# Weaving the scatter of one expert pair into the gate and up matmuls of the next

## Chip, core and metric

The kernel runs on one core of one Trainium2 chip. The metric is the device time of one execution in microseconds (us), as the median of several runs. The five engines of the core run their own instruction streams and meet through semaphores: TensorE (PE in the profile; its weight loads are listed apart as PEld), VectorE (DVE), ScalarE (ACT), GpSimd (POOL) and SyncE (SP), which here only issues DMAs.

## What is computed

Two layers of a hybrid encoder over 512 tokens of width 1024. Each layer is a token mixer, a cross-attention into 256 memory tokens, and a mixture of experts (MoE); only the MoE matters here:

```python
def hierarchical_moe(x, ...):            # 32 experts, top 2 of 8 in the best of 4 groups
    ...
    xs = x_pad[slot_tok].reshape(n_blocks, MOE_BLOCK, d)
    def expert_block(args):
        xb, e = args
        return (jax.nn.silu(xb @ w_gate[e]) * (xb @ w_up[e])) @ w_down[e]
    ys = lax.map(expert_block, (xs, block_eid)).reshape(n_slots, d)
    y = jnp.zeros((n_tok + 1, d), f32).at[slot_tok].add(ys.astype(f32) * slot_w[:, None])[:n_tok]
```

`w_gate` and `w_up` are 1024 x 512 per expert, `w_down` is 512 x 1024, all in float32.

## The kernel before

The program is a list of stages (even mixer, cross-attention, MoE, odd mixer, cross-attention, MoE, store). The class `Moe` is the MoE of one layer. It takes the experts two at a time: 16 pairs per layer, 64 token slots for each expert, so the two experts of a pair fill 128 rows. Everything below is the order in which the instructions are written; each engine works its own stream in order, and semaphores held in `PairSignals` join the streams. `g` counts pairs over both layers.

On PE, one pass of `body` for pair g (line 981) is:

- `gate_up` (L824): 32 matmuls into bank 2 for the gate, then 32 into bank 3 for up (L837). Each has 64 stationary columns (the slots of one expert), and those of the two experts, `e` = 0 and 1, go to the two halves of the bank's rows. First it waits for the gathered tokens (`x_stored`), the emptied banks (`turn_stored`, `hT_stored`) and the weights.
- `scatter` (L860) of pair g-1: eight steps. Step j multiplies a 128 x 128 block of `turned` (the slot-to-token matrix of pair g-1) with the two parts of `y` (high and low, L867 and L868) into bank 6 or 7. Before the first step PE waits for `turn_stored` and for `y_low`, the semaphore that says that DVE has stored the low parts; before step j it waits for `sc_added`, which says that the bank it will write has been emptied, that is, that the sum of step j-2 is done.
- `turn` (L800): transposes the slot matrix of pair g (L807, L811), after waiting for `gated` and for `hid`, the gated hidden rows of pair g. `turn_hidden` (L815) transposes these rows (L820).
- `gather` (L786) of pair g+1: 96 bfloat16 matmuls (L796).
- `down` (L844) of pair g: 32 matmuls (L856), again of 64 stationary columns, into banks 4 and 5.

DVE's `body` (L1177) is: `choose` for g+1 (L766), `hidden` for g (L883, the product of SiLU(gate) and up, which raises `hid`), `add_scattered` for g-1 (L894, eight sums of 128 x 512 from bank 6 or 7 into `h`), `weigh` (L781, L784) and `store_gathered` (L875) for g+1, and `rest_of_down` for g (L932, which makes the low part of `y` out of banks 4 and 5 and raises `y_low`). ACT does `silu` (L900), `store_turned` (L907, L911), `store_hidden` (L918) and `store_down` (L925, the high part of `y`, on which L932 waits). SP loads the six weight blocks of 2 MB of each pair (L724), each as soon as PE reports its slot free: the slots of down at the first gate matmul, those of gate at the first up matmul, those of up at `turn`.

The first pair of a layer has no scatter in it, and after the last pair the last scatter stands by itself. So a scatter stands inside `body` 15 times in each layer.

Of the kernel before, what the change touches and what calls it, by code (L numbers as in the profile page):

```python
# [38 lines left out]
KD = D // P  # L39
# [235 lines left out]
class Norm:  # L275
# [36 lines left out]
    def dve(self, dve):  # L312
        k = self.k
        n = self.n
        if self.ready:
            dve.wait_ge(*self.ready)
        dve.wait_ge(self.sq, self.sq0 + n)
        dve.tensor_scalar(self.stat[:, 4:4 + n], self.stat[:, 0:n], 1.0 / D, EPS, ALU.mult,
                          ALU.add).then_inc(self.ms, 1)
        dve.wait_ge(self.rt, self.rt0 + 1)  # L320
        k.dlink(dve.reciprocal(self.stat[:, 12:12 + n], self.stat[:, 8:8 + n]))

        def scale(i):
            dve.tensor_scalar(self.rows(i), self.src(i), self.stat[:, 12 + i:13 + i], None,
                              ALU.mult).then_inc(self.hn, 1)

        scale(0)
        scale(1)
        for i in range(n):
            for half in range(2):  # L330
                bank, full = k.R.empty()
                dve.wait_ge(k.R.full, full)
                dve.tensor_tensor(  # L333
                    self.dst[:, 4 * half:4 * half + 4, i * P:(i + 1) * P],
                    bank.rearrange("p (a t) -> p a t", a=4),
                    spread(self.gain[:, 4 * half:4 * half + 4], P), ALU.mult,
                ).then_inc(k.R.free, 1)
            if i + 2 < n:
                scale(i + 2)

    def pe(self, pe):
        k = self.k
        for i in range(self.n):
            pe.wait_ge(self.hn, self.hn0 + i + 1)
            for half in range(2):
                bank, free = k.R.fill()
                pe.wait_ge(k.R.free, free)
                for a in range(4):
                    c = 4 * half + a
                    mm = pe.transpose(bank[:, a * P:(a + 1) * P], self.rows(i)[:, c * P:(c + 1) * P], k.c("ident"))  # L350
                    k.W.first(mm)
                mm.then_inc(k.R.full, 1)
# [307 lines left out]
class Moe:  # L660
# [160 lines left out]
                              k.c("ident"))  # L821
        mm.then_inc(sg.hT_full, 1)

    def gate_up(self, pe, sg, g, wait, w, alone=False, free_first=False):  # L824

        k = self.k
        pe.wait_ge(sg.x_stored, 2 * g + 2)
        for u in range(2):
            if not alone:
                pe.wait_ge(*((sg.turn_stored, g), (sg.hT_stored, g))[u])  # L830
            wait(2 * u)
            wait(2 * u + 1)
            bank = k.banks[2 + u]
            for c in range(KD):
                for e in range(2):
                    wt = w[2 * u + e].rearrange("p (k n) -> p k n", k=KD)
                    mm = pe.matmul(bank[e * CAP:(e + 1) * CAP, :], self.xsT[:, c, e * CAP:(e + 1) * CAP],  # L837
                                   wt[:, c, :], start=c == 0, stop=c == KD - 1)
                    if c == 0 and e == 0 and (u == 1 or free_first):

                        self.freed(mm)
            mm.then_inc((sg.g_full, sg.u_full)[u], 1)

    def down(self, pe, sg, g, wait, w, alone=False):  # L844
        k = self.k
# [11 lines left out]
                                   wt[:, m, n * 512:(n + 1) * 512], start=m == 0, stop=m == 3)  # L857
            mm.then_inc(sg.y_full, 1)

    def scatter(self, pe, sg, g):  # L860
        k = self.k
        pe.wait_ge(sg.turn_stored, g + 1)
        pe.wait_ge(sg.y_low, 2 * g + 2)
        for j in range(8):
            i, n = j // 2, j % 2
            pe.wait_ge(sg.sc_added, 8 * g + j + 1)
            pe.matmul(k.banks[6 + n], self.turned[:, i, :], self.y[:, 0, n, :], start=True, stop=False)  # L867
            pe.matmul(k.banks[6 + n], self.turned[:, i, :], self.y[:, 1, n, :], start=False,  # L868
                      stop=True).then_inc(sg.sc_full, 1)

    def store_gathered(self, dve, sg, g):
        k = self.k
# [71 lines left out]
    def pe(self, pe):  # L944
        k, sg = self.k, self.main
        self.norm.pe(pe)
        bank, free = k.R.fill()
        pe.wait_ge(k.R.free, free)
        pe.wait_ge(k.R.free, k.R.stored(k.R.filled - 1))
        wr = k.s(f"w_route{self.l}").rearrange("p (k n) -> p k n", k=KD)  # L950
        for i in range(NT):
            for c in range(KD):
                mm = pe.matmul(bank[:, i * 36:(i + 1) * 36], self.uT[:, c, i * P:(i + 1) * P], wr[:, c, :],
                               start=c == 0, stop=c == KD - 1)
        mm.then_inc(k.R.full, 1)
        bank, free = k.R.fill()
        pe.wait_ge(k.R.free, free)
        pe.wait_ge(self.routed, self.routed0 + 1)
        for i in range(NT + 1):
            for j in range(min(i + 1, NT)):  # L960
                mm = pe.matmul(bank[:, i * NE:(i + 1) * NE], k.c("supper") if j == i else k.c("ones"),
                               self.member[:, j, :], start=j == 0, stop=j == min(i, NT - 1))
        mm.then_inc(k.R.full, 1)

        pe.wait_ge(k.A.free, k.A.all())
        pe.wait_ge(k.R.free, k.R.all())
        n0 = k.W.taken
        w = [k.W.slots[(n0 + j) % WSLOTS] for j in range(6)]

        def wait_main(pair):  # L970
            def wait(j):
                s = (n0 + j) % WSLOTS
                pe.wait_ge(k.W.full[s], 16 * pair + 16 * ((n0 + j) // WSLOTS + 1))
            return wait

        self.freed = lambda mm: mm.then_inc(k.W.free, 2)
        assert k.W.owed == 0
        pe.wait_ge(self.part, self.part0 + 3 * NT)
        self.gather(pe, sg, self.l * PAIRS)

        def body(pair, g, first, last):
            wait = wait_main(pair)
            alone = first and self.l == 0
            self.gate_up(pe, sg, g, wait, w, alone, free_first=not first)
            if not first:
                self.scatter(pe, sg, g - 1)
            self.turn(pe, sg, g)
            self.turn_hidden(pe, sg, g)
            if not last:
                self.gather(pe, sg, g + 1)  # L990
            self.down(pe, sg, g, wait, w, alone)

        self.each(pe, body)
        self.scatter(pe, sg, self.l * PAIRS + PAIRS - 1)
        k.W.taken += 6 * PAIRS
        k.W.owed += 2

        def again(g, pair):
            sm = self.more
            self.freed = lambda mm: None  # L1000
            wait = lambda j: pe.wait_ge(self.more_w, 96 * g + 96)
            self.gather(pe, sm, g)
            self.gate_up(pe, sm, g, wait, w, alone=True)
            self.turn(pe, sm, g)
            self.turn_hidden(pe, sm, g)
            self.down(pe, sm, g, wait, w, alone=True)
            self.scatter(pe, sm, g)

        self.further(pe, again)
# [157 lines left out]
    def dve(self, dve):  # L1167
        k, sg = self.k, self.main
        self.norm.dve(dve)
        self.route(dve)  # L1170
        g0 = self.l * PAIRS
        self.choose(dve, sg, g0, 0, 0, alone=True)
        self.split_gates(dve)
        self.weigh(dve, sg, g0, 0, alone=True)
        self.store_gathered(dve, sg, g0)

        def body(pair, g, first, last):  # L1177
            if not last:
                self.choose(dve, sg, g + 1, 0, pair + 1)
            self.hidden(dve, sg, g)  # L1180
            if not first:
                self.add_scattered(dve, sg, g - 1)
            if not last:
                self.weigh(dve, sg, g + 1, pair + 1)
                self.store_gathered(dve, sg, g + 1)
            self.rest_of_down(dve, sg, g)

        self.each(dve, body)
        self.add_scattered(dve, sg, g0 + PAIRS - 1)

        def again(g, pair):
            sm = self.more

            b = dve.snap((g - pair) // PAIRS + 1, min_val=1, max_val=NPASS - 1)
            self.choose(dve, sm, g, b, pair, alone=True)
            self.weigh(dve, sm, g, pair, alone=True)
            self.store_gathered(dve, sm, g)
            self.hidden(dve, sm, g)
            self.rest_of_down(dve, sm, g)
            self.add_scattered(dve, sm, g)  # L1200

        self.further(dve, again, after=lambda: dve.drain().then_inc(self.more_done, 1))
# [1521 lines left out]
```

## Time and profile before

| | |
|---|---|
| median of 3 runs | 2796.14 us (2793.59 to 2797.71) |
| profiled execution | 2791.78 us, span 2790.0 us |
| mean granted TensorE clock | 0.964 of full speed |
| PE busy | 2590.8 us (93%) |
| DVE, ACT, POOL busy | 852.0, 529.9, 250.5 us (31%, 19%, 9%) |
| HBM read | 494.86 MB |

The profile is that of one execution. A "busy" engine is one that works on an instruction; matmuls overlap one another, so the time between the starts of two matmuls says more than the duration of one. "Idle before, releaser" is the time for which an engine had nothing in work ahead of an instruction, and what ended it. "L837" is line 837 of the kernel before. In the groups of rows below, "x64" counts merged instructions, and the duration of such a row runs from the first one's start to the last one's end.

### The profile page before, as it was taken

Reading aid. Unit: us, or ns where it says so; the run is one execution under the profiler, and the core shown is the slowest. Engines: PE = TensorE matmul, PEld = TensorE weight load, DVE = VectorE, ACT = ScalarE, POOL = GpSimd, SP = SyncE. Lnnn points to the kernel's source line nnn. Section 1 sums busy time; section 2 is a strip of 40 time slices with the busy share of each in tenths; the row PEclk is TensorE's granted clock in tenths of the full one; section 3 lists DMA queues with packets and bytes.
Section 4 is the critical chain, followed back from the end, with each engine's and each line's share of the span. In section 5 each row is a group of like instructions: output and inputs, shape, how many; then the busy total and the mean of one; then the engine's idle time right before and its main releaser. Section 6 shows DMA issues by size and latency. Waiting matters only on the chain.

```text
span 2790.0 us, 31204 instructions
## 1 busy us (share of the span) xinstructions
PE 2590.8 (93%) x12704; PEld 1412.0 (51%) x12704; DVE 852.0 (31%) x1535; ACT 529.9 (19%) x1050; POOL 250.5 (9%) x193
## 2 busy tenths in 40 slices
PE   7999899997999999979899899989999799999996
PEld 3545446545444444444784586454654454444443
DVE  2144411213222223334552562062111222222233
ACT  1131200212111111123322321092011201111111
POOL 0004200002000000001531352000000200000000
PEclk9999999997999999989899899999999799999998
DMA  4210204103998999831001001002302169899994
GB/s 202 91 60 31 106 0 180 61 30 121 400 383 368 386 386 386 367 121 60 1 31 60 31 1 61 30 1 106 149 32 91 60 263 389 372 377 386 387 386 186
DMA packets 35714, 498.14 MB, mean 179 GB/s; under 512 B 3888, under 2 KB 3888, under 8 KB 5808
## 3 DMA queue, kind: packets, MB, share of 16 engines
q1 hardware_dynamic: 34944, 494.35, 43.5%
q0 software_dynamic: 688, 2.62, 0.2%
q8 instruction: 60, 0.98, 0.2%
q14 instruction: 22, 0.18, 0.0%
HBM read 494.86 MB, written 2.10 MB: 178 GB/s over the span
## 4 chain that ended last, share of the span: by engine, by line
PE 86%; DVE 7%; ACT 3%; issue 2%; POOL 1%; PEldq 0%; DMA 0%; DVEq 0%; PEld 0%; ACTq 0%; POOLq 0%
PE bank L837 16%; PE bank L613 10%; PE bank L856 8%; PE bank L1937 7%; PE bank L796 6%; PE bank L1376 6%; PE bank L2019 4%; PE bank L435 4%; PE bank L1947 3%; PE bank L867 3%; DVE h L894 2%; PE bank L420 2%; PE bank L461 2%; PE bank L1433 2%; PE bank L868 1%
## 5 line engine op out<-in xcount | busy, mean ns | idle before, releaser
L837 PE MATMUL bank<-weights,arena 128*64 128x512 f32 x2048 | 445.0, 592 | 1.6 <-DVE arena L875 1.6
L837 PEld LDWEIGHTS bank<-weights,arena 128*64 128x64 f32 x2048 | 147.0, 137 | 293.1 <-issue 291.2
L613 PE MATMUL bank<-weights,arena 128*128 128x512 f32 x640 | 276.3, 593 | 3.4 <-ACT arena L532 1.4
L856 PE MATMUL bank<-weights,arena 128*64 128x512 f32 x1024 | 226.8, 595 | 2.7 <-ACT arena L918 2.7
L1937 PE MATMUL bank<-arena,weights 128*128 128x512 f32 x512 | 225.6, 597 | 0.8 <-DVE arena L2443 0.8
L613 PEld LDWEIGHTS bank<-weights,arena 128*128 128x128 f32 x640 | 121.4, 190 | 155.8 <-issue 150.2
L796 PE MATMUL bank<-arena 128*128 128x128 bf16 x3072 | 179.8, 221 | 6.3 <-DVE arena L766 6.3
L796 PEld LDWEIGHTS bank<-arena 128*128 128x128 bf16 x3072 | 177.1, 99 | 6.9 <-issue 6.5
L894 DVE TENSOR_TENSOR h<-h,bank 128x512 f32<-128x512 f32 x256 | 164.7, 685 | 25.0 <-PE bank L868 23.5
L1376 PE MATMUL bank<-arena,weights 128*128 128x512 f32 x384 | 168.8, 598 | 1.3 <-DVE arena L333 1.3
L1937 PEld LDWEIGHTS bank<-arena,weights 128*128 128x128 f32 x512 | 96.4, 192 | 114.2 <-issue 113.1
L867 PE MATMUL bank<-y_parts,token_of_slot 128*128 128x512 f32 x256 | 124.4, 486 | 27.4 <-DVE h L894 24.2
L856 PEld LDWEIGHTS bank<-weights,arena 128*64 128x64 f32 x1024 | 70.7, 137 | 134.2 <-issue 127.9
L883 DVE TENSOR_TENSOR arena<-arena,bank 128x512 f32<-128x512 f32 x32 | 22.0, 688 | 378.1 <-PE bank L837 378.1
L1376 PEld LDWEIGHTS bank<-arena,weights 128*128 128x128 f32 x384 | 72.7, 192 | 88.7 <-issue 87.2
L435 PE MATMUL bank<-arena,weights 128*128 128x512 f32 x256 | 110.4, 593 | 2.6 <-DVE arena L333 2.6
L867 PEld LDWEIGHTS bank<-y_parts,token_of_slot 128*128 128x128 f32 x256 | 47.7, 186 | 125.7 <-DVE h L894 95.0
L932 DVE SCALAR_TENSOR_TENSOR y_parts<-bank,arena,y_parts 128x512 fp32r<-128x512 f32 x64 | 48.1, 751 | 206.2 <-ACT y_parts L925 206.2
L925 ACT ACTIVATE y_parts<-bank,arena 128x512 fp32r<-128x512 f32 x64 | 44.0, 687 | 324.1 <-PE bank L856 324.1
L630 DVE TENSOR_TENSOR h<-h,bank 128x512 f32<-128x512 f32 x32 | 22.0, 688 | 272.8 <-PE bank L613 272.8
L868 PE MATMUL bank<-y_parts,token_of_slot 128*128 128x512 f32 x256 | 101.4, 396 | 0.0
L2520 POOL TENSOR_TENSOR arena<-arena 128x512 f32<-128x512 f32 x24 | 24.3, 1039 | 773.1 <-DVE arena L2319 719.5
(367 smaller groups left out, 2941.7 us busy)
## 6 DMA issues: line engine op xcount, KB each, us to landing
weights<-in_moe_w_gate SPq DMA_DIRECT2D x64, 2048.0 KB, 11.9
weights<-in_moe_w_up SPq DMA_DIRECT2D x64, 2048.0 KB, 11.2
weights<-in_moe_w_down SPq DMA_DIRECT2D x64, 2048.0 KB, 11.1
weights<-in_od_w_in SPq DMA_DIRECT2D x11, 2048.0 KB, 8.3
weights<-in_ev_w_in SPq DMA_DIRECT2D x8, 2048.0 KB, 18.1
weights<-in_xa_wk SPq DMA_DIRECT2D x4, 2048.0 KB, 9.1
weights<-in_xa_wq SPq DMA_DIRECT2D x4, 2048.0 KB, 11.3
weights<-in_xa_wv SPq DMA_DIRECT2D x4, 2048.0 KB, 15.0
```

Of the source, the lines that this page charges most:

```text
L435: mm = pe.matmul(bank, w[:, c, m * P:(m + 1) * P], self.uT[:, c, :], start=c == 0, stop=c == KD - 1)
L613: mm = pe.matmul(bank, t[:, i * P:(i + 1) * P], w[:, c % 4, n * 512:(n + 1) * 512], start=c == 0, stop=c == len(tiles) - 1)
L796: mm = pe.matmul(bank[:, a * P:(a + 1) * P], part[:, i, c * P:(c + 1) * P], self.S[:, i, :], start=i == j == 0, stop=i == NT - 1 and j == 2)
L837: mm = pe.matmul(bank[e * CAP:(e + 1) * CAP, :], self.xsT[:, c, e * CAP:(e + 1) * CAP], wt[:, c, :], start=c == 0, stop=c == KD - 1)
L856: mm = pe.matmul(k.banks[4 + n][e * CAP:(e + 1) * CAP, :], self.hT[:, m, e * CAP:(e + 1) * CAP], wt[:, m, n * 512:(n + 1) * 512], start=m ...
L867: pe.matmul(k.banks[6 + n], self.turned[:, i, :], self.y[:, 0, n, :], start=True, stop=False)
L868: pe.matmul(k.banks[6 + n], self.turned[:, i, :], self.y[:, 1, n, :], start=False, stop=True).then_inc(sg.sc_full, 1)
L894: dve.tensor_tensor(hs, hs, k.banks[6 + n], ALU.add).then_inc(sg.sc_added, 1)
L1376: mm = pe.matmul(bank, w[:, c, m * P:(m + 1) * P], self.uT[:, c, :], start=c == 0, stop=c == KD - 1)
L1937: mm = pe.matmul(bank, w[:, c, m * P:(m + 1) * P], self.uT[:, c, :], start=c == 0, stop=c == KD - 1)
L1947: mm = pe.matmul(bank, self.uT[:, c, i * P:(i + 1) * P], w[:, c, :], start=c == 0, stop=c == KD - 1)
L2019: product = lambda x, y: lambda out, h: pe.matmul(out, x[:, h, :], y[:, h, :], start=True, stop=True)
```

## The change

The scatter is split into `scatter_ready` (the waits for `turn_stored` and `y_low`) and `scatter_one` (one step with its wait for `sc_added`). `gate_up` takes the number of the pair to be scattered, calls `scatter_ready` ahead of everything else, and calls one step after every second value of `c`, that is after every four matmuls: steps 0 to 3 stand in the gate half, 4 to 7 in the up half, the last one behind the last up matmul. On DVE `add_scattered` moves ahead of `hidden`. The last scatter of each layer and the further passes (`again`) keep their form.

```diff
--- before.py
+++ after.py
@@ -821,9 +821,11 @@
                               k.c("ident"))
         mm.then_inc(sg.hT_full, 1)
 
-    def gate_up(self, pe, sg, g, wait, w, alone=False, free_first=False):
-
-        k = self.k
+    def gate_up(self, pe, sg, g, wait, w, alone=False, free_first=False, scattered=None):
+
+        k = self.k
+        if scattered is not None:
+            self.scatter_ready(pe, sg, scattered)
         pe.wait_ge(sg.x_stored, 2 * g + 2)
         for u in range(2):
             if not alone:
@@ -839,7 +841,10 @@
                     if c == 0 and e == 0 and (u == 1 or free_first):
 
                         self.freed(mm)
-            mm.then_inc((sg.g_full, sg.u_full)[u], 1)
+                if c == KD - 1:
+                    mm.then_inc((sg.g_full, sg.u_full)[u], 1)
+                if c % 2 and scattered is not None:
+                    self.scatter_one(pe, sg, scattered, 4 * u + c // 2)
 
     def down(self, pe, sg, g, wait, w, alone=False):
         k = self.k
@@ -857,16 +862,23 @@
                                    wt[:, m, n * 512:(n + 1) * 512], start=m == 0, stop=m == 3)
             mm.then_inc(sg.y_full, 1)
 
-    def scatter(self, pe, sg, g):
-        k = self.k
+    def scatter_ready(self, pe, sg, g):
         pe.wait_ge(sg.turn_stored, g + 1)
         pe.wait_ge(sg.y_low, 2 * g + 2)
+
+    def scatter_one(self, pe, sg, g, j):
+
+        k = self.k
+        i, n = j // 2, j % 2
+        pe.wait_ge(sg.sc_added, 8 * g + j + 1)
+        pe.matmul(k.banks[6 + n], self.turned[:, i, :], self.y[:, 0, n, :], start=True, stop=False)
+        pe.matmul(k.banks[6 + n], self.turned[:, i, :], self.y[:, 1, n, :], start=False,
+                  stop=True).then_inc(sg.sc_full, 1)
+
+    def scatter(self, pe, sg, g):
+        self.scatter_ready(pe, sg, g)
         for j in range(8):
-            i, n = j // 2, j % 2
-            pe.wait_ge(sg.sc_added, 8 * g + j + 1)
-            pe.matmul(k.banks[6 + n], self.turned[:, i, :], self.y[:, 0, n, :], start=True, stop=False)
-            pe.matmul(k.banks[6 + n], self.turned[:, i, :], self.y[:, 1, n, :], start=False,
-                      stop=True).then_inc(sg.sc_full, 1)
+            self.scatter_one(pe, sg, g, j)
 
     def store_gathered(self, dve, sg, g):
         k = self.k
@@ -981,9 +993,7 @@
         def body(pair, g, first, last):
             wait = wait_main(pair)
             alone = first and self.l == 0
-            self.gate_up(pe, sg, g, wait, w, alone, free_first=not first)
-            if not first:
-                self.scatter(pe, sg, g - 1)
+            self.gate_up(pe, sg, g, wait, w, alone, free_first=not first, scattered=None if first else g - 1)
             self.turn(pe, sg, g)
             self.turn_hidden(pe, sg, g)
             if not last:
@@ -1177,9 +1187,9 @@
         def body(pair, g, first, last):
             if not last:
                 self.choose(dve, sg, g + 1, 0, pair + 1)
-            self.hidden(dve, sg, g)
             if not first:
                 self.add_scattered(dve, sg, g - 1)
+            self.hidden(dve, sg, g)
             if not last:
                 self.weigh(dve, sg, g + 1, pair + 1)
                 self.store_gathered(dve, sg, g + 1)
```

## Rows read from the trace of the kernel before

**Rows 1.** the page: shares of the chain, and the group of L867

```profile
PE 86%; DVE 7%; ACT 3%; issue 2%; POOL 1%; PEldq 0%; DMA 0%; DVEq 0%; PEld 0%; ACTq 0%; POOLq 0%
...
L867 PE MATMUL bank<-y_parts,token_of_slot 128*128 128x512 f32 x256 | 124.4, 486 | 27.4 <-DVE h L894 24.2
```

**Rows 2.** busy time by stretch: engines, then clock, DMA share, GB/s

```profile
673.90:902.67 228.77, 222.48 (x1579) 108.42 (x1578) 62.78 (x105) 25.03 (x62) 0.00 (x0) 1.00 0.89 367
...
902.67:935.49 32.82, 32.05 (x222) 15.41 (x220) 9.59 (x16) 3.67 (x9) 0.00 (x0) 1.00 0.92 383
...
2282.80:2315.60 32.80, 32.03 (x222) 15.41 (x220) 9.60 (x16) 3.67 (x9) 0.00 (x0) 1.00 0.94 388
...
2760.00:2770.00 10.00, 7.88 (x32) 3.01 (x28) 4.60 (x7) 1.37 (x2) 0.00 (x0) 1.00 0.00 1
```

**Rows 3.** the same view, the scatter of one pair

```profile
916.51:922.31 5.80, 5.03 (x18) 2.46 (x17) 4.94 (x8) 0.00 (x0) 0.00 (x0) 1.00 1.02 435
```

**Rows 4.** order of time: start, duration; end of down, start of gate

```profile
902.67 13.90 PE L837 MATMUL bank<-weights,arena 128*64 128x512 f32 x64
...
902.89 0.69 ACT L925 ACTIVATE y_parts<-bank,arena 128x512 fp32r<-128x512 f32 x1 [2.75 <-PE bank L856]
...
903.61 0.75 DVE L932 SCALAR_TENSOR_TENSOR y_parts<-bank,arena,y_parts 128x512 fp32r<-128x512 f32 x1 [2.68 <-ACT y_parts L925]
...
904.28 0.68 DVE L766 TENSOR_TENSOR arena<-consts,arena 128x512 bf16<-128x512 f32 x1
```

**Rows 5.** order of time, the same pair: into the scatter and out of it

```profile
915.55 0.14 PEld L837 LDWEIGHTS bank<-weights,arena 128*64 128x64 f32 x2 [0.29 <-issue]
...
916.50 0.19 PEld L867 LDWEIGHTS bank<-y_parts,token_of_slot 128*128 128x128 f32 x1 [0.81 <-issue]
...
916.51 0.50 PE L867 MATMUL bank<-y_parts,token_of_slot 128*128 128x512 f32 x1
...
916.84 0.40 PE L868 MATMUL bank<-y_parts,token_of_slot 128*128 128x512 f32 x1
...
917.36 1.29 DVE L894 TENSOR_TENSOR h<-h,bank 128x512 f32<-128x512 f32 x2
...
918.11 0.50 PE L867 MATMUL bank<-y_parts,token_of_slot 128*128 128x512 f32 x1 [0.40 <-DVE h L894]
...
922.07 0.40 PE L868 MATMUL bank<-y_parts,token_of_slot 128*128 128x512 f32 x1
...
922.31 0.40 PE L807 MATMUL bank<-ident,arena 128*128 128x128 bf16 x4
```

**Rows 6.** order of time: the gather, its last matmul, and into down

```profile
923.12 5.52 PE L796 MATMUL bank<-arena 128*128 128x128 bf16 x96
...
928.42 0.22 PE L796 MATMUL bank<-arena 128*128 128x128 bf16 x1
...
928.57 0.65 PE L856 MATMUL bank<-weights,arena 128*64 128x512 f32 x2
...
929.05 0.14 PEld L856 LDWEIGHTS bank<-weights,arena 128*64 128x64 f32 x2 [0.29 <-issue]
```

**Rows 7.** order of time: end of a layer, down and the scatter alone

```profile
2762.63 1.46 PE L856 MATMUL bank<-weights,arena 128*64 128x512 f32 x6
...
2765.71 0.47 PE L867 MATMUL bank<-y_parts,token_of_slot 128*128 128x512 f32 x1 [1.62 <-issue]
```

**Rows 8.** order of time: a layer's first pair, hidden rows and turn

```profile
691.75 0.69 DVE L883 TENSOR_TENSOR arena<-arena,bank 128x512 f32<-128x512 f32 x1 [13.46 <-PE bank L837]
...
692.55 0.24 PEld L807 LDWEIGHTS bank<-ident,arena 128*128 128x128 bf16 x4 [1.73 <-issue]
...
692.59 0.38 PE L807 MATMUL bank<-ident,arena 128*128 128x128 bf16 x4 [0.88 <-DVE arena L883]
```

**Rows 9.** DMA issues: SP in order of time, and time to landing

```profile
910.75 0.93 SPq L724 DMA_DIRECT2D weights<-in_moe_w_gate  x2
...
weights<-in_moe_w_gate SPq DMA_DIRECT2D x2, 2048.0 KB, 13.0
```

## The prediction

> **What bounds the kernel now.** I read the shares of the chain first: PE holds 86% of the chain that ended last, DVE 7% [rows 1]. DVE's part comes largely from the scatter, where PE's L867 sat idle for 24.2 us behind L894 [rows 1]. Divided by 30 scatters inside `body`, that is an estimate of 0.8 us each, the most obvious thing for the change to win.
>
> The view by stretch comes next. A pair takes 32.82 us in the first layer and 32.80 in the second, with PE busy for 32.05 of it and the clock granted in full [rows 2]. The reader should see that this is a stage set by PE's own order, and that its period repeats, so whatever a pair gains or loses counts 30 times (15 pairs in each of two layers). DMA is busy too, 0.92 of the stretch at 383 GB/s, while it moves 435 GB/s in the scatter [rows 2, 3]. Six blocks of 2048 KB are 12.58 MB; at 435 GB/s they need 28.9 us, so DMA becomes the bound only if the period falls under that. PE gains at most a few us here and loses otherwise; DMA stays behind.
>
> Within the pair, gate and up are 64 matmuls in 32 couples (the two experts side by side). From the first start to the last end they take 13.90 us [rows 4], and three couples of `down`, of the same shape, 1.46 [rows 7]; so couples start (13.90 - 1.46) / 29 = 0.43 us apart, and the last one runs for 1.46 - 2 x 0.43 = 0.60. The scatter after it takes 5.80 us, in which DVE is busy 4.94 and PE 5.03 [rows 3].
>
> **What the change removes.** The scatter's 5.80 us as a block go, the 0.8 us of PE waiting for the sums among them. Woven, a step comes every 0.86 us of gate work plus its own time, while a sum takes 0.69 us and two banks alternate. So DVE keeps up and PE should not wait for L894 any more. That part of the idea holds.
>
> **What a woven step costs on PE.** No step stands between gate matmuls in the trace, but both changes of shape do. Out of the 64-column matmuls into the 128-column ones: the last couple starts at 902.67 + 31 x 0.43 = 915.98, the next could start at 916.41, and L867 starts at 916.51, 0.10 late [rows 4, 5]. The reason is in the weight loads. The load of a gate couple starts while the couple ahead still runs (915.55 for 915.98), but L867's load waits until 916.50, PEld idle for 0.81 us, though nothing it waits for is late [rows 5]. The load then shows again: L867 to L868 takes 0.33 us, where L868 to the next takes 0.24 [rows 5]. Back into 64 columns: the gather's last matmul starts at 928.42 and down's first at 928.57, 0.15 where gather matmuls start (5.52 - 0.22) / 95 = 0.06 apart, so 0.09 late; the load of the third couple, which starts with the second couple, stands at 929.05, 0.48 after the first instead of 0.43, 0.05 more [rows 6]. One step therefore costs 0.10 + 0.33 + 0.24 + 0.09 + 0.05 = 0.81 us. Bounds: without a load shown, 2 x 0.24 = 0.48; if each of the two changes also paid the 0.15 us that a waiting first matmul shows below, 1.11. I take 0.81, since both of its halves are seen with the same operand shapes or, for the return, the same target.
>
> Seven steps return to gate or up; the eighth goes on to `turn`. Up to the start of the last L868 that is 7 x 0.81 + 0.10 + 0.33 = 6.10 us. Before, the same stretch ran from 916.41 to 922.07, 5.66 us [rows 5]. Weaving thus costs +0.44 us a pair, although the waits for the sums are gone.
>
> The Trainium skill, "TensorE: Matmul & The Clock Gate", specification table, says that PE's queue has a partial reorder window that pulls weight loads ahead of matmuls in flight. By that rule alone a step would cost 0.48 us; the trace agrees within one shape and shows the opposite where the shape changes.
>
> **What the moved wait costs: the head.** `scatter_ready` now stands ahead of the gate matmuls, and its `y_low` comes from the end of the pair before. Down's second half has to be finished, then ACT works from 902.89 for 0.69 us, and DVE's L932 from 903.61 for 0.75, to 904.36 [rows 4]. Before, this was hidden by the gate matmuls that had started at 902.67. Now everything in PE's stream queues behind the wait: the 64 gate and up matmuls, the SiLU that needs them, the release of down's slots. The trace has the same wait where the layer's last scatter stands right behind down: the last couple of L856 starts at 2762.63 + 2 x 0.43 = 2763.49 and L867 at 2765.71, 2.22 us later [rows 7]. Inside `body` the next couple came after 0.43, so this is +1.79. Four further waits (`x_stored`, `turn_stored`, two weight slots) stand behind `y_low` and are worked off only after it. Where PE passes two waits before `turn`, the load comes at 692.55, 0.11 after L883's end at 692.44, against 0.06 after one wait (918.05 to 918.11) [rows 5, 8]; 0.05 for each further wait gives 0.20. Bounds 0 and 0.40. With the 0.05 of a first couple whose load shows, the head costs 1.79 + 0.20 + 0.05 = +2.04 us.
>
> **What the order on DVE costs: the tail.** `hidden` used to run at once behind up, under the scatter, and `turn` never waited for it. Now it stands behind eight sums, and the eighth needs the eighth step, which follows the last up matmul. From the start of the last L868: 0.40 until it ends, 0.05 to DVE, 1.29 for two operations of 128 x 512 back to back [rows 5], 0.15 to the first matmul of `turn` (692.44 to 692.59) [rows 8]: 1.89 us. Before, `turn` came 0.24 after that L868 [rows 5]. The tail costs +1.65 us. Bounds: 1.5, if the release is as quick as at one wait, and 1.8, if the two DVE operations do not overlap.
>
> **What costs nothing.** `choose` (0.68 us at 904.28) stands ahead of the first sum and ends at 904.96; the first step comes after a head that ends past 904.4 and 0.86 us of gate work, so it is hidden [rows 4]. SiLU and `store_turned` find what they need as before. No DMA is added; the slots of down are released some 2 us later and those of up some 4. A gate block issued at 910.75 lands 13.0 us later, at 923.8, and is used at 935.49 [rows 2, 9], so at least 11 us of cover are left, and the longer period adds to it.
>
> **Sum.** +2.04 + 0.44 + 1.65 = +4.13 us a pair, a period of 36.9 us; 30 x 4.13 = +124 us. Against the profiled execution: 2791.78 + 124 = 2916 (span 2914). The median shown stands 4.4 us above that execution, so the forecast for a median is 2796 + 124 = **2920 us**, slower by 4.4%.
>
> **Rivals.**
>
> *Changing shape is free*: the loads are pulled ahead, a step costs 0.48. Seven steps save 7 x 0.33, the eighth 0.19, together 2.5 us a pair; +1.6 x 30 = +49, 2845 us. For it: the load of a gate couple is early. Against: the 0.81 us idle of PEld and the return at 928.57 [rows 5, 6].
>
> *A woven step is dearer*: each has its own wait for `sc_added` and shows 1.11 us: 8 x 0.30 x 30 = +72 more, 2992 us. For it: PE's instructions can't run far ahead past a wait. Against: the sum for step j-2 is done about 1.5 us after that step began (0.33 + 0.40 + 0.05 + 0.69 + 0.06), and step j comes two strides of 0.86 + 0.81 us later.
>
> *The clock falls*: the pauses of 1.8 and 1.5 us in each pair lower the grant from 2.4 to 1.2 GHz for a part of the period. Each us of PE's work that runs at half the clock takes one us more; at 1.5 us a pair that is +45, 2965 us. Against: the grant is 1.00 over the stretch with the first pair's pauses and over the one with the 1.62 us pause at 2765 [rows 2, 7].
>
> *The wait at the head costs nothing*, because gate matmuls run past it: 2920 - 61 = 2859 us. Against: the wait is the first thing in `gate_up`, and L867 in [rows 7] did wait. The Trainium skill, "TensorE: Matmul & The Clock Gate", "What overlaps and what doesn't", calls matmuls strictly first in, first out; no run here could show one that overtakes.
>
> *Faster: the steps run in the shadow of the gate couples.* A gate couple runs for 0.60 us in a stride of 0.43, so one could hope that a step fills what is left. To make up for head and tail a step must fall under about 0.81 - 4.13 / 8 = 0.29 us. At 0.10 a step the pair would gain 8 x 0.71 - 4.13 = 1.55 us: 2796 - 47 = 2750. Against: a step is two matmuls over all 128 columns, and their starts are never closer than 0.24, so 0.48 is the least that rows show [rows 5].
>
> **How the numbers follow.** The forecast, all three terms near their rows, has a chance of 0.78; free change of shape 0.07; dearer steps 0.06; the clock 0.04; no wait at the head 0.02; steps in the shadow 0.03, of which 0.01 within 0.2%. The bounds of the terms, taken together the same way, give 0.4 + 0.15 us a pair for head and tail and most of the step's width: the likeliest case alone runs from 2900 to 2945, and the range from 2885 to 2960 also takes in half of what lies toward dearer steps and a lowered clock. It leaves out the cases below 2885 (0.12) and a part of those above. 0.2% (5.6 us) is about what a measurement of this kernel tells from no change. Faster 0.02, same 0.01, slower 0.97.
>
> **What would show it.** Right: the period of a pair near 36.9 us; PE's first gate matmul waits for DVE's L932 in 30 pairs, for 1.6 to 2 us; L807 waits for `hidden` in 30 more; L867's waits for the sums are gone but for the two lone scatters; from the last couple ahead of a step to the couple after it 0.43 + 0.8 us. Wrong: a first gate matmul 0.43 us behind down, loads of L867 ahead of their turn, a clock under 1.00 inside the stage, or a wait for weights.

## The result and the profile after

The changed kernel takes 2936.3 us (median of 4 runs, 2933.2 to 2941.33) where the kernel before takes 2795.23: a ratio of 1.0506, interval [1.0487, 1.0524]. The forecast of 2920 was 16 us short; the range of 2885 to 2960 holds the time. Line numbers moved: gate and up are now L839, the steps L874 and L875, down L861, the sums L906, the hidden product L895, the parts of `y` L937 (ACT) and L944 (DVE).

The page of the changed kernel first, the lines that answer to [rows 1]:

```profile
span 2933.5 us, 31232 instructions
...
PE 86%; DVE 6%; ACT 3%; issue 3%; POOL 1%; PEldq 0%; DMA 0%; DVEq 0%; PEld 0%; ACTq 0%; POOLq 0%
...
L839 PE MATMUL bank<-weights,arena 128*64 128x512 f32 x2048 | 504.2, 616 | 60.1 <-DVE y_parts L944 55.0
...
L874 PE MATMUL bank<-y_parts,token_of_slot 128*128 128x512 f32 x256 | 128.9, 504 | 4.6 <-issue 3.2
```

The wait for the sums is gone: the idle time of the first scatter matmul fell from 27.4 to 4.6 us. In its place the gate matmuls wait 55.0 us for L944. And the mean duration of a gate matmul is 616 ns, where it was 592, although the change does not touch one. Part of the rise belongs to the couples right behind a change of shape (`late`, below, has 603); the rest is the first sign of something the forecast did not count.

By stretches (length, then PE, PEld, DVE, ACT and POOL busy, granted clock, DMA share, GB/s), two pairs of the changed kernel, and three stretches around the head of the second:

```profile
933.58:970.65 37.07, 33.64 (x220) 14.71 (x221) 9.99 (x17) 3.67 (x9) 0.00 (x0) 1.00 0.87 339
1007.73:1046.45 38.72, 35.29 (x220) 15.06 (x221) 9.99 (x17) 3.67 (x9) 0.00 (x0) 0.96 0.83 325
1005.17:1008.05 2.88, 0.92 (x6) 0.23 (x4) 1.35 (x2) 0.69 (x1) 0.00 (x0) 0.99 0.14 57
1008.10:1011.45 3.35, 3.35 (x9) 0.90 (x6) 0.00 (x0) 0.00 (x0) 0.00 (x0) 0.51 0.45 83
1011.60:1021.00 9.40, 9.40 (x40) 2.83 (x38) 2.76 (x4) 0.60 (x1) 0.00 (x0) 1.00 0.97 411
```

A usual pair takes 37.08 us, against 32.82 in [rows 2]; 36.9 was forecast. But 8 of the 28 pairs that lie whole inside the two loops take 38.7, and in each of them the granted clock falls right behind the head's pause (0.51 from 1008.10 to 1011.45, that is nearly all of it at 1.2 GHz), while the stretch ahead of it stands at 0.99 and that behind it at 1.00. In the other pairs the same pause leaves the clock at 1.00.

Two further falls stand outside these pairs, in the last pair of each layer. That pair has no gather behind `turn`, so PE stops a second time ahead of down, and here the clock falls although no head is near. The second layer's, first the stretch, then its down, which took 7.09 us before:

```profile
2898.95:2902.37 3.42, 3.06 (x8) 1.00 (x10) 0.00 (x0) 0.31 (x1) 0.00 (x0) 0.50 0.00 0
```

```profile
2897.01 0.38 PE L807 MATMUL bank<-ident,arena 128*128 128x128 bf16 x4 [1.47 <-DVE arena L895]
...
2899.31 8.58 PE L861 MATMUL bank<-weights,arena 128*64 128x512 f32 x32 [1.35 <-ACT arena L930]
```

The account, from the span of 2790.0 to that of 2933.5: 30 x 4.26 = 128 us by the three terms of the forecast, 8 x 1.64 = 13 us by the clock in the loops, and 2 x 1.5 = 3 us by the clock in the two last pairs. These sum to 144 us against 143.5 measured.

In order of time, the end of down and the start of gate (answers to [rows 4]):

```profile
928.45 3.17 PE L861 MATMUL bank<-weights,arena 128*64 128x512 f32 x14
...
931.67 0.69 ACT L937 ACTIVATE y_parts<-bank,arena 128x512 fp32r<-128x512 f32 x1 [2.74 <-PE bank L861]
932.39 0.75 DVE L944 SCALAR_TENSOR_TENSOR y_parts<-bank,arena,y_parts 128x512 fp32r<-128x512 f32 x1 [2.68 <-ACT y_parts L937]
...
933.58 1.94 PE L839 MATMUL bank<-weights,arena 128*64 128x512 f32 x8 [1.96 <-DVE y_parts L944]
```

The last down couple starts at 931.02 (928.45 + 6 x 0.43), the first gate couple at 933.58: 2.55 us apart where it was 0.43. PE waits through ACT and then DVE, and starts 0.44 us after L944's end (933.14), where one wait took 0.06 [rows 5]. The forecast has four further waits come on top here; no run takes them out. Their number alone does not set the 0.44: the last pair of a layer stands outside the loop, has the same waits ahead of its first gate couple, and starts 0.21 us after L944's end (1233.07):

```profile
1232.32 0.75 DVE L944 SCALAR_TENSOR_TENSOR y_parts<-bank,arena,y_parts 128x512 fp32r<-128x512 f32 x1 [2.68 <-ACT y_parts L937]
...
1233.28 1.94 PE L839 MATMUL bank<-weights,arena 128*64 128x512 f32 x8 [1.72 <-issue]
```

One woven step (answers to [rows 5, 6]), and the end of the woven stretch (to [rows 5, 8]), in order of time:

```profile
943.04 0.19 PEld L874 LDWEIGHTS bank<-y_parts,token_of_slot 128*128 128x128 f32 x1 [0.81 <-issue]
943.04 0.50 PE L874 MATMUL bank<-y_parts,token_of_slot 128*128 128x512 f32 x1
...
943.37 0.40 PE L875 MATMUL bank<-y_parts,token_of_slot 128*128 128x512 f32 x1
943.70 0.20 PEld L839 LDWEIGHTS bank<-weights,arena 128*64 128x64 f32 x4 [0.36 <-issue]
...
944.18 0.14 PEld L839 LDWEIGHTS bank<-weights,arena 128*64 128x64 f32 x2 [0.29 <-issue]
...
945.57 0.50 PE L874 MATMUL bank<-y_parts,token_of_slot 128*128 128x512 f32 x1
...
953.49 0.40 PE L875 MATMUL bank<-y_parts,token_of_slot 128*128 128x512 f32 x1
953.93 0.69 DVE L906 TENSOR_TENSOR h<-h,bank 128x512 f32<-128x512 f32 x1 [1.84 <-PE bank L875]
954.53 0.68 DVE L895 TENSOR_TENSOR arena<-arena,bank 128x512 f32<-128x512 f32 x1
955.33 0.24 PEld L807 LDWEIGHTS bank<-ident,arena 128*128 128x128 bf16 x4 [1.87 <-issue]
955.36 0.38 PE L807 MATMUL bank<-ident,arena 128*128 128x128 bf16 x4 [1.47 <-DVE arena L895]
```

From step to step it is 2.53 us (943.04 to 945.57): four couples of 0.43 and 0.81 for the step. Each change of shape shows as in the kernel before: the load of L874 is not ahead of its matmul, 0.33 to L875, another 0.33 to the gate couple, and that couple's successor 0.48 later. At the end the last sum and the hidden product follow one another on DVE, and `turn` starts 1.87 us after the last L875 (953.49 to 955.36), against 0.24 before.

### The profile page after: what moved, and what is told of

Same layout as the page of the kernel before. It is cut to its first block, busy times and chain, and to the rows that moved or that the text cites. A ratio compares the mean times of both kernels' runs of the same rounds, so it can differ in the third digit from the quotient of the medians.

```text
span 2933.5 us, 31232 instructions
## 1 busy us (share of the span) xinstructions
PE 2655.7 (91%) x12704; PEld 1395.0 (48%) x12704; DVE 863.2 (29%) x1535; ACT 530.5 (18%) x1050; POOL 250.4 (9%) x193
## 4 chain that ended last, share of the span: by engine, by line
PE 86%; DVE 6%; ACT 3%; issue 3%; POOL 1%; PEldq 0%; DMA 0%; DVEq 0%; PEld 0%; ACTq 0%; POOLq 0%
PE bank L839 17%; PE bank L613 9%; PE bank L861 8%; PE bank L1947 7%; PE bank L796 6%; PE bank L1386 6%; PE bank L2029 4%; PE bank L435 4%; PE bank L874 4%; PE bank L1957 3%; PE bank L875 2%; PE bank L420 2%; PE bank L461 2%; PE bank L1443 2%; PE bank L2122 1%
## 5 line engine op out<-in xcount | busy, mean ns | idle before, releaser
L839 PE MATMUL bank<-weights,arena 128*64 128x512 f32 x2048 | 504.2, 616 | 60.1 <-DVE y_parts L944 55.0
L906 DVE TENSOR_TENSOR h<-h,bank 128x512 f32<-128x512 f32 x256 | 175.4, 688 | 478.2 <-PE bank L875 478.2
L839 PEld LDWEIGHTS bank<-weights,arena 128*64 128x64 f32 x2048 | 130.0, 137 | 318.6 <-issue 316.7
L861 PE MATMUL bank<-weights,arena 128*64 128x512 f32 x1024 | 229.8, 602 | 2.7 <-ACT arena L930 2.7
L874 PEld LDWEIGHTS bank<-y_parts,token_of_slot 128*128 128x128 f32 x256 | 48.4, 189 | 211.9 <-issue 206.1
L861 PEld LDWEIGHTS bank<-weights,arena 128*64 128x64 f32 x1024 | 71.4, 138 | 136.6 <-issue 130.3
L874 PE MATMUL bank<-y_parts,token_of_slot 128*128 128x512 f32 x256 | 128.9, 504 | 4.6 <-issue 3.2
L944 DVE SCALAR_TENSOR_TENSOR y_parts<-bank,arena,y_parts 128x512 fp32r<-128x512 f32 x64 | 48.0, 751 | 211.4 <-ACT y_parts L937 211.4
L937 ACT ACTIVATE y_parts<-bank,arena 128x512 fp32r<-128x512 f32 x64 | 44.0, 688 | 327.1 <-PE bank L861 327.1
L630 DVE TENSOR_TENSOR h<-h,bank 128x512 f32<-128x512 f32 x32 | 22.0, 688 | 272.8 <-PE bank L613 272.8
L875 PE MATMUL bank<-y_parts,token_of_slot 128*128 128x512 f32 x256 | 101.8, 398 | 0.0
L912 ACT ACTIVATE arena<-bank 128x512 f32<-128x512 f32 x32 | 19.1, 598 | 390.6 <-PE bank L839 390.6
```

Of the source, the lines that this page charges most:

```text
L861: mm = pe.matmul(k.banks[4 + n][e * CAP:(e + 1) * CAP, :], self.hT[:, m, e * CAP:(e + 1) * CAP], wt[:, m, n * 512:(n + 1) * 512], start=m ...
L906: dve.tensor_tensor(hs, hs, k.banks[6 + n], ALU.add).then_inc(sg.sc_added, 1)
```

## The experiments

The theory: three separate terms a pair, head (the wait's place), visits (changes of shape) and tail (the order on DVE), and since the result a fourth, the clock that falls behind pauses. The rival: weaving costs by itself, through each step's wait or load, and a wait taken away comes back elsewhere. All times below stand beside the kernel before on the same chip (2792.6 to 2793.6 us in these groups). A "usual" pair is one at full clock.

**The head alone, taken out of the changed kernel (`late`).**

```diff
-        if scattered is not None:
-            self.scatter_ready(pe, sg, scattered)
         pe.wait_ge(sg.x_stored, 2 * g + 2)
...
                 if c % 2 and scattered is not None:
+                    if u == 0 and c == 1:
+                        self.scatter_ready(pe, sg, scattered)
                     self.scatter_one(pe, sg, scattered, 4 * u + c // 2)
```

> The changed kernel, but the two waits for the finished down output (turn_stored, y_low) stand right ahead of the first woven step instead of ahead of the gate matmuls. If the head is the price of the wait's place: the first step's load is due about 1.8 us behind the first gate matmul, just when y_low comes, so a usual pair falls from 37.08 us to about 35.0 and the time to about 2860 (no fall of the clock inside the stage) to 2875 us. If the wait only moves on to the first step, the period stays above 36.5 and the time near 2920 or more.

Measured: 2858.95 us, ratio 1.0235 [1.0218, 1.0252]. A pair of this kernel by stretch, and its first matmuls in order of time:

```profile
742.50:777.40 34.90, 33.43 (x222) 14.71 (x220) 9.98 (x16) 3.67 (x9) 0.00 (x0) 1.00 0.92 362
```

```profile
704.60 3.17 PE L861 MATMUL bank<-weights,arena 128*64 128x512 f32 x14
707.60 1.89 PE L837 MATMUL bank<-weights,arena 128*64 128x512 f32 x8
709.43 0.49 PE L874 MATMUL bank<-y_parts,token_of_slot 128*128 128x512 f32 x1
```

Gate follows down at 0.43 us again (707.17 + 0.43 = 707.60), and the first step stands 1.83 us behind it, hardly later than without any wait (4 x 0.43 + 0.10). Four couples are just enough to hide the wait (L944 ends at 709.29, the step's load stands at 709.42): it did not move, it vanished. The clock is at 1.00 in every pair. One statement's place was worth 77 us of the 141.

**The tail (`hid7`), and both (`late_hid7`).** On DVE the hidden product goes ahead of the eighth sum; `add_scattered` now takes the steps that it is to do:

```diff
-                self.add_scattered(dve, sg, g - 1)
+                self.add_scattered(dve, sg, g - 1, range(7))
             self.hidden(dve, sg, g)
+            if not first:
+                self.add_scattered(dve, sg, g - 1, range(7, 8))
```

> The changed kernel, but on VectorE the hidden product stands ahead of the eighth sum instead of behind it. If the tail is the price of the order on VectorE: the turn comes 0.6 us instead of 1.86 after the last scatter matmul, the usual period falls by about 1.25 to 35.8 us, the time to about 2885 to 2900 us. If the turn waits for something else at the end of the woven stretch, nothing changes (2936).

> Both of the above. If head and tail are separate terms, they add up: a usual period of about 33.7 us, about 2822 us, no fall of the clock inside the stage, and still slower than before, by the weaving itself (changes of matmul shape) and what is left of the tail. If the waits were the whole loss, it would come out faster than before (under 2790).

Measured: `hid7` 2892.64 us, 1.0354 [1.0336, 1.0372], a usual pair 35.8 us, 6 of 28 pairs with a fall of the clock; `late_hid7` 2820.47 us, 1.0097 [1.008, 1.0114], without one. The end of the woven stretch in `late_hid7`, and one of its pairs by stretch:

```profile
760.99 0.40 PE L875 MATMUL bank<-y_parts,token_of_slot 128*128 128x512 f32 x1
761.60 0.38 PE L807 MATMUL bank<-ident,arena 128*128 128x128 bf16 x4 [0.22 <-DVE arena L895]
```

```profile
741.12:774.77 33.65, 33.43 (x223) 14.72 (x221) 10.04 (x16) 3.67 (x9) 0.00 (x0) 1.00 0.94 376
```

`turn` now comes 0.61 us behind the last step, 1.25 sooner, and the usual pair is shorter by as much (34.90 to 33.65 from `late`, 37.08 to 35.8 from the changed kernel). Head and tail add up. And with both nearly gone weaving still loses 0.83 us a pair: PE works on almost without a pause (33.43 of 33.65 us), so this is the price of the visits, 0.44, and what is left of the tail, 0.61 - 0.24 = 0.37.

**Head and tail alone, in the kernel before (`b_head`, `b_order`).** Nothing is woven; the two waits are put ahead of `gate_up` as well, or the two statements on DVE change places:

```diff
             alone = first and self.l == 0
+            if not first:
+                pe.wait_ge(sg.turn_stored, g)
+                pe.wait_ge(sg.y_low, 2 * g)
             self.gate_up(pe, sg, g, wait, w, alone, free_first=not first)
```

```diff
-            self.hidden(dve, sg, g)
             if not first:
                 self.add_scattered(dve, sg, g - 1)
+            self.hidden(dve, sg, g)
```

> The kernel before, with nothing woven, only the two waits of the scatter put ahead of the gate matmuls as well. If the head stands alone: PE's first gate matmul comes about 2.5 us behind the last down matmul instead of 0.43, the pair takes about 34.95 us, the time is about 2860 us (more, if the pause makes the clock fall). If the wait costs only in company with the weaving, 2796.

> The kernel before, with nothing woven, only the sums ahead of the hidden product on VectorE. If the tail stands alone: the turn comes 1.86 us instead of 0.24 after the last scatter matmul, while the sums start up to 0.1 us sooner; the pair takes about 34.4 us, the time is about 2843 us. Otherwise 2796.

Measured: `b_head` 2882.05 us, 1.0312 [1.0295, 1.0329]; `b_order` 2853.93 us, 1.0212 [1.0195, 1.0229]. A usual pair of each by stretch, and what PE waited for in `b_head` (us in total, times, longest):

```profile
742.91:777.90 34.99, 32.24 (x221) 16.23 (x221) 9.60 (x17) 3.68 (x9) 0.00 (x0) 1.00 0.87 360
```

```profile
740.75:775.18 34.43, 32.21 (x222) 15.43 (x220) 9.66 (x16) 3.68 (x9) 0.00 (x0) 1.00 0.90 365
```

```profile
PE bank L837 <- DVE y_parts L932: 55.1, 28, 2.0
...
PE bank L867 <- DVE h L894: 24.1, 95, 0.4
```

The usual pairs are those expected, 34.99 and 34.43 us, so each term stands without any weaving. The times are 22 and 11 us over the figures expected, most of it because the clock fell in 12 of the 28 pairs of `b_head`, behind the head's pause (1.70 us each), and in 5 of `b_order`, behind the tail's (1.64 us each). The waits table of `b_head` shows both prices side by side: it pays for the new wait and keeps the old one.

**Two steps a visit (`twos`).**

```diff
-                if c % 2 and scattered is not None:
-                    self.scatter_one(pe, sg, scattered, 4 * u + c // 2)
+                if c % 4 == 3 and scattered is not None:
+                    for j in range(2):
+                        self.scatter_one(pe, sg, scattered, 4 * u + c // 4 * 2 + j)
```

> The changed kernel, but two steps at a time, after the fourth and the eighth value of c in each half: four visits to the 128-column shape for eight steps instead of eight. If a visit costs 0.34 us beyond the matmuls themselves, the pair loses 4 x 0.34 = 1.36 us and gains up to 0.2 at the tail, where two sums are still open: about 35.9 us, about 2890 to 2900 us. If the step's price is in its own wait or in its load, not in the change of shape, the period stays near 37.1 us and the time near 2936.

Measured: 2915.84 us (2900.15 to 2924.8), 1.0421 [1.0388, 1.0454]. Two pairs by stretch:

```profile
705.86:741.74 35.88, 32.32 (x221) 15.52 (x221) 9.63 (x17) 3.68 (x9) 0.00 (x0) 1.00 0.88 352
741.74:779.27 37.53, 33.98 (x221) 16.00 (x221) 9.62 (x17) 3.68 (x9) 0.00 (x0) 0.95 0.85 335
```

The usual pair is the one expected, 35.88 us: four visits fewer save 1.36 us (4 x 0.34), and the tail, where two sums are still open, costs 0.13 more (PE idles 1.60 us ahead of `turn` instead of 1.47). The step's own wait for `sc_added` is still there eight times, so it is not what a visit costs. The time is not: the clock fell in 22 of the 28 pairs of the profiled execution, always behind the head's pause, which gives back most of the gain. The runs of this kernel scatter more than the others' too. A count of falls belongs to an execution, and what decides in which pair the clock falls stays open.

**No change of shape (`halves32`).** Each step in couples of 64-column matmuls, like gate and up, and in plain 32-bit form:

```diff
-        pe.matmul(k.banks[6 + n], self.turned[:, i, :], self.y[:, 0, n, :], start=True, stop=False)
-        pe.matmul(k.banks[6 + n], self.turned[:, i, :], self.y[:, 1, n, :], start=False,
-                  stop=True).then_inc(sg.sc_full, 1)
+        for part in range(2):
+            for t in range(2):
+                half = slice(64 * t, 64 * t + 64)
+                mm = pe.matmul(k.banks[6 + n][half, :], self.turned[:, i, half].bitcast(F32), self.y[:, part, n, :].bitcast(F32),
+                               start=part == 0, stop=part == 1)
+        mm.then_inc(sg.sc_full, 1)
```

> The changed kernel, each woven step as 64-column matmuls in couples, in the plain 32-bit form of the gate matmuls (four couples a step, 4 x 0.43 = 1.72 us of matmuls), so that nothing changes shape between a step and the gate matmuls. If the 0.34 us of a visit come from the change of shape, a stride from step to step is 1.72 + 1.72 = 3.44 us and a usual pair takes about 44.4 us, with the steps' loads early. If they come from the step's wait or its other operands, the stride is 3.78 us and the pair about 47 us.

Measured: 3156.78 us in one run; a pair by stretch, its matmuls and its loads in order of time:

```profile
752.12:796.57 44.45, 41.02 (x268) 19.33 (x269) 9.97 (x17) 3.67 (x9) 0.00 (x0) 1.00 0.72 283
```

```profile
755.58 1.92 PE L839 MATMUL bank<-weights,arena 128*64 128x512 f32 x8
757.29 1.92 PE L877 MATMUL bank<-y_parts,token_of_slot 128*64 128x512 f32 x8
759.01 1.92 PE L839 MATMUL bank<-weights,arena 128*64 128x512 f32 x8
```

```profile
753.00 0.17 PEld L839 LDWEIGHTS bank<-weights,arena 128*64 128x64 f32 x2 [0.26 <-issue]
753.43 0.17 PEld L877 LDWEIGHTS bank<-y_parts,token_of_slot 128*64 128x64 f32 x2 [0.26 <-issue]
```

The stride is 3.43 us (755.58 to 759.01), two times 1.72 with nothing between, and the steps' loads come as early as those of the gate couples, in spite of the step's own wait. So neither that wait nor the step's operands cost time. This run takes out two changes at once, the one between 64 and 128 columns and the one between the step's form of float32 (fp32r in the rows of L937 and L944) and the plain one. That the columns matter is shown where the form changes at 128 columns: from L868 to `turn`'s bfloat16 the starts are 0.24 us apart (922.07 to 922.31 [rows 5]), as inside the scatter. A change between the two forms of float32 at one width is in no run. As a kernel it is far worse, since the plain form needs 1.72 us for what takes 0.47 otherwise.

**Weaving with every term taken out (`late_twos`, `late_twos_hid6`).** Two steps a visit and the late waits; in the second also the hidden product ahead of the last two sums (`range(6)`, then `range(6, 8)`, in the form of `hid7`).

> Two steps a visit, and the waits for the down output right ahead of the first visit. If the pause at the head is what makes the clock fall, the falls go with it, and every pair takes 35.87 - 2.13 = 33.74 us: about 2822 us. If the clock falls by the scatter steps or by the pause at the tail, 33.7 and 35.4 us stand side by side and the time is about 2860 us.

> The same, and on VectorE the hidden product ahead of the last two sums. The turn then waits for the steps alone: the first turn matmul 0.24 us behind the last scatter matmul instead of 2.0. If the terms add up: 33.74 - 1.76 = 32.0 us a pair, 0.8 under the kernel before, about 2771 us, the first woven kernel that is faster than before, and slower than the one with four banks. If the weaving itself has a cost beyond its visits, 32.8 or more.

Measured: `late_twos` 2821.91 us, 1.0099 [1.0082, 1.0116], 33.7 us a usual pair, a fall of the clock in 2 of 28 pairs, both behind the tail's pause. `late_twos_hid6` 2766.12 us, 0.9901 [0.9884, 0.9917], 31.9 us a pair and no fall. The end of a woven stretch of the latter:

```profile
721.86 0.39 PE L875 MATMUL bank<-y_parts,token_of_slot 128*128 128x512 f32 x1
722.09 0.40 PE L876 MATMUL bank<-y_parts,token_of_slot 128*128 128x512 f32 x1
722.33 0.40 PE L807 MATMUL bank<-ident,arena 128*128 128x128 bf16 x4
```

`turn` follows at 0.24 us, the two last sums run under `turn` and the gather. Taking the head's pause out of `twos` took all 22 falls behind it away, and those two came behind the tail. So the falls go with the pauses and not with the steps; `b_head` and `b_order` have them without any woven step. A pause alone is not enough, though: `halves32` makes the gate matmuls wait for y's low part 28 times, up to 2.0 us, and keeps the tail, and the clock is at 1.00 in all its pairs.

**No weaving, four banks (`four`).** The kernel before, its scatter still one block, but through banks 0, 1, 6 and 7 in turn; the semaphore of the sums starts at 4 instead of 2, and the next gather waits for the sums out of banks 0 and 1:

```diff
-            pe.matmul(k.banks[6 + n], self.turned[:, i, :], self.y[:, 0, n, :], start=True, stop=False)
...
+            bank = k.banks[(0, 1, 6, 7)[j % 4]]
+            pe.matmul(bank, self.turned[:, i, :], self.y[:, 0, n, :], start=True, stop=False)
...
             if not last:
+                pe.wait_ge(sg.sc_added, 8 * g + 2)
                 self.gather(pe, sg, g + 1)
```

> The kernel before, the scatter in one block, but over four banks: 0 and 1, which the gather does not need at that time, beside 6 and 7, and the next gather waits for the sums out of 0 and 1. If PE's loss in the scatter was the two banks, the block falls from 5.8 to about 3.9 us (eight steps of 0.47), the pair to about 30.9 us, the time to about 2740 us. If the weights then come late (12.58 MB a pair would need 407 GB/s of the 435 seen), the period stops between 30.9 and 32.8. If VectorE's sums set the block whatever the banks, 2796.

Measured: 2739.18 us, ratio 0.9805 [0.9788, 0.9821], the fastest of all. A scatter in order of time, and a pair by stretch:

```profile
750.35 0.50 PE L868 MATMUL bank<-y_parts,token_of_slot 128*128 128x512 f32 x1
...
754.08 0.40 PE L869 MATMUL bank<-y_parts,token_of_slot 128*128 128x512 f32 x1
754.32 0.40 PE L807 MATMUL bank<-ident,arena 128*128 128x128 bf16 x4
```

```profile
736.52:767.50 30.98, 30.98 (x223) 15.75 (x221) 9.32 (x16) 3.67 (x9) 0.00 (x0) 1.00 0.97 405
```

The block takes 3.97 us where it took 5.80 [rows 3], with one visit to the 128-column shape, and PE never stops in the pair. DMA moves 405 GB/s, and the most seen over a stretch of the kernel before is 435 [rows 3], so the next limit is near, but no weight is late.

## Why the prediction came out as it did

*The period and the removed wait.* Right. The sums no longer hold PE up (27.4 to 4.6 us), and each pair counted alike up to the clock.

*The visit, 0.81 us a step.* Right: 2.53 us from step to step is 4 x 0.43 + 0.81. That the change of shape is what costs is shown by `halves32` (no change of shape, nothing between) and by the usual pair of `twos` (half the visits, half the price). The reason given, a weight load that is not pulled ahead there, is what the rows show at each change; whether the late load costs the time, or PE stops at the change and the load is late with it, no run separates. The Trainium skill, "TensorE: Matmul & The Clock Gate", specification table, has the queue pull loads ahead of matmuls in flight; that holds within a shape (753.43 for a step that starts at 753.86 in `halves32`) and not across a change (943.04 for 943.04 in the changed kernel).

The working was loose in one place: a woven step comes every four couples, 1.72 us of gate work, not every 0.86 us, since each matmul call of the 32-bit form is two instructions in the trace (the description of the change has the same slip: it is every four calls). The sum counts visits, so it did not change; the margin left to DVE is larger than it said.

*The head, +2.04 us.* Right in kind and 6% low: 2.55 - 0.43 = 2.12 between the couples, and 0.05 in the first one, 2.17, which is also what `b_head` measures alone (34.99 - 32.82). The term that was mis-sized is the 0.20 us for four further waits; from the scatter alone at a layer's end, 2.22, to 2.55 it is 0.33. What makes them dearer in the loop than in a layer's last pair stays open.

*The tail, +1.65 us.* Right: 1.87 - 0.24 = 1.63, alone in `b_order` as well.

*What costs nothing.* Right: `choose` and the weights held nobody up in the changed kernel.

*The clock.* Here a step failed. The sum has no term for it, and the rival "the clock falls" got a chance of 0.04, against it that [rows 2] stand at 1.00 over stretches with pauses of this length. Those rows show such pauses once or twice in a layer; that they would stay harmless when they come in every pair does not follow from them. It fell in 8 of 28 pairs and took 1.64 us of each, 13 us, and 3 us more in the two last pairs. That is 16 of the 19.5 us by which the span, 2933.5, exceeds the 2914 forecast for it; the remaining 3.5 are the three terms, 4.26 us a pair in the trace where 4.13 were predicted. That the time still lies in the range is in part luck: by an estimate, a fall in every pair, as in 13 of the first layer's 14 loop pairs of `twos`, would have cost 30 x 1.64 = 49 us instead of 16, and the time would have passed 2960.

*The rivals.* Free change of shape, dearer steps and a head that costs nothing are out by the rows above; steps in the shadow of the gate couples would have shown in the stride. The rival of the clock came true in part, beside the forecast and not in its place.

## What to carry to other kernels

Weaving moves waits as well as work: put each wait directly ahead of the first instruction that needs it, and look at what used to run under the block that is taken apart (here the hidden product, whose result the next block needs). Count how often the matmul shape changes, because each visit to another column width costs PE about a third of a microsecond here. And before moving a stalled block into other work, ask what stalls it: here two more buffers removed the stall where it stood, and gained more than the best weave.

## What was not expected of the hardware

Where PE pauses for 1.5 to 2 us in every pair, the granted clock can fall to 1.2 GHz right behind the pause: in 8 of 28 pairs of the changed kernel, 6 of `hid7`, 12 of `b_head` and 22 of `twos` behind the head, and in 5 and 2 of `b_order` and `late_twos`, which pause at the tail alone. It does not fall in any pair of `late`, which has the same tail as the changed kernel, nor in `halves32`, which has both pauses. `late_hid7`, `late_twos_hid6` and `four`, with next to no pause, have no fall either. The falls are evenly spaced: every second pair in `b_head`, every third or fourth in the changed kernel, 13 pairs in a row in `twos`. A fall costs 1.6 to 1.7 us. So the price of a repeated pause can be near twice its length, and it differs between kernels whose pauses look alike; what sets the difference, and which pair is hit, is not settled by these runs.
